# A hybrid scan layer on eight cores: the chunk-state products from float32 operands to fp32r high and low parts

## The chip, the cores and the metric

The program runs on one Trainium2 chip, on 8 cores (two dies of four). Every core runs the same program on its own slice of the tokens; nothing is exchanged between cores. The time of a run is the device time of the slowest core in microseconds (us). On each core TensorE (PE in the profile) multiplies, VectorE (DVE), ScalarE (ACT) and GpSimd (POOL) work on tiles, and SyncE (SP) issues most DMAs; engines wait for each other through semaphores.

## The reference, cut to what matters

One layer of a streaming encoder: a Mamba-2 scan branch and a window-attention branch share an input projection, are gated and merged, and a convolutional feed-forward (FFN) follows. The scan's state, which the change is about:

```
# per chunk; x, B, C after the causal convolution and SiLU
acs = cumsum(dt * A)
y = einsum(decay * (C . B), x) + einsum(C, h) * exp(acs)
xt = x * exp(acs[-1] - acs)
h = h * exp(acs[-1]) + einsum('blgn,blgrp->bgrpn', B, xt)
```

There are 8 groups with 4 heads of 64 channels each, and a state of 128 per head. 512 prompt tokens go to seven cores, the 32 tokens of the second request group to the eighth. Inputs, weights and results are float32.

## The kernel before

**Tiling.** Each core takes a window of 512 tokens (`WIN`, four tiles `TT` of 128) that ends with its own ones, and computes the scan's group over that window, so no state passes between cores. Activations lie with channels on partitions; a projection tile is 128 channels by 512 tokens. The projections are made from fp32r parts: the weights `w` and the activations `h` are split in a high and a low part, and three products (high.high, high.low, low.high; lines L441 to L443) add up in PSUM. ScalarE makes the high parts (L359), VectorE the low ones (L367, the value less its high part).

**Stages.** The prologue norms the window; then come keys, values and the first projections, the query and z products, and from about 141 us the scan, one group after the other; after it the gates, the three output products, and from 403 us the FFN. In the scan, loop pass `g` (1 to 7) projects the four tiles of group `g` (X0, X1, B, C) and finishes group `G = g - 1`; group 7 is finished behind the loop, between units of the gate weights.

**Order.** All five engines have their program written out by hand, and each runs its own in order. In a loop pass TensorE runs: projection of X0 (`weights_by_tokens`), `turn_group(G)` (transposes of B, X0, X1 of group G to tokens on partitions, L1546, the decay sums and the C.B product, L1549 to L1552), the projection of X1, `state(G)`, `scores(G)` (attention), the projection of B, C's transpose, a quarter of the modulation weights (L495), `outputs(G)` (L1576, L1579), `turn_probs(G)` (L1587), another piece of modulation, `values(G)` (L1596). `turn_group` waits for the previous group's y (`y_ready`, VectorE L1235), its probabilities (`p_t_read`), and SiLU of the group's tiles.

**The state products.** `turn_group` leaves B in PSUM bank 3 and x in banks 4 and 5. ScalarE copies B to `b_tok` (L823) and goes on with the exponentials of the decays (L826) and `take_conv(g, X0)` (L654, L753, L754), the copies out of PSUM that start the convolution of the next X0. VectorE makes `x_w`, x times its decay to the end of the window (two instructions, L1178), and `x_dt` and `x_d` (L1184); then it goes on with `convolve(g, X0)` (L1093, L1095). `state(G)` (L1560) multiplies `b_tok` and `x_w` for the four token tiles in float32: tiles 0 to 2 into one half of bank 3, the last tile into the other. VectorE adds the halves up in `states` (L1204 to L1208).

**The convolution chain.** For X0, X1 and B in turn: ScalarE's `take_conv`, VectorE's `convolve`, ScalarE's tanh (L764), VectorE's SiLU (L1106). Between them lie the softmax (L1213 to L1223 on VectorE, L833 to L840 on ScalarE) and the splits of the next group's weights. VectorE's last work on a group is `scan_output` (L1230 to L1235), which makes y.

Of the kernel before, what the change touches and what calls it, by code (L numbers as in the profile page):

```python
# [15 lines left out]
F32 = mybir.dt.float32  # L16
F32R = mybir.dt.float32r
# [101 lines left out]
def build(nc, i, o):  # L119
# [8 lines left out]
    with top:  # L128
# [71 lines left out]
        x_w = sb("x_w", [P, TT, GC])  # L200
        b_tok = sb("b_tok", [P, WIN])
# [34 lines left out]
        p_t = sb("p_t", [P, 2, KEYS], F32, g_st)  # L236

        key_mask, dt_rows = pr[:, 0, :], dec[:].rearrange("p h t -> p (h t)")
        z_rest_th = b_tok
# [28 lines left out]
        bank_done = sem("bank_done")  # L268

# [265 lines left out]
        with nc.Block(no_gpsimd_drain=True) as block:  # L535
# [114 lines left out]
            def _(act):  # L650
# [169 lines left out]
                def turned_group(G):  # L820

                    act.wait_ge(group_turned, G + 1)
                    act.activation(b_tok[:], psum[:, 3, :], ACT.Copy).then_inc(b_read, 1)  # L823
                    if G >= 1:
                        act.wait_ge(y_done, G)
                    act.activation(dec[:, :, Q0:], psum[:, 6, 0:HPG * QT].rearrange("p (h t) -> p h t", h=HPG), ACT.Exp).then_inc(dec_exp, 1)  # L826

# [29 lines left out]
                for g in range(1, GROUPS):  # L857
                    G, s, p = g - 1, 3 * g, G_P + PER_GROUP * g
                    turned_group(G)
                    take_conv(g, X0, w_used, s + 1)  # L860
# [25 lines left out]
                turned_group(G)  # L886
                exponentials(G)
# [107 lines left out]
            def _(dve):  # L995
# [174 lines left out]
                def turned_group(G):  # L1170
# [4 lines left out]
                    for t in range(2):  # L1175
                        hs = slice(HPG * G + 2 * t, HPG * G + 2 * t + 2)
                        cs = slice(P * t, P * (t + 1))
                        dve.tensor_tensor(x_w[:, :, cs].rearrange("p i (h d) -> p i h d", d=HD),  # L1178
                                          psum[:, 4 + t, :].rearrange("p (i h d) -> p i h d", i=TT, d=HD),
                                          bcast(w_end[:, :, hs], HD), ALU.mult)  # L1180
# [5 lines left out]
                    ins.then_inc(x_read, 1)  # L1186
# [38 lines left out]
                def scan_output(G):  # L1225
# [3 lines left out]
                    dve.wait_ge(x_read, G + 1)  # L1229
# [32 lines left out]
                turned_group(G)  # L1262
                decay_weights(G)
# [151 lines left out]
            def _(pe):  # L1415
# [138 lines left out]
                def state(G):  # L1554

                    pe.wait_ge(b_read, G + 1)
                    pe.wait_ge(x_read, G + 1)
                    for n in range(TT):
                        a = 0 if n < TT - 1 else GC
                        mm = pe.matmul(psum[:, 3, a:a + GC], b_tok[:, P * n:P * (n + 1)], x_w[:, n, :], start=n in (0, TT - 1),  # L1560
                                       stop=n >= TT - 2)
                    mm.then_inc(state_done, 1)

                def scores(j):
                    pe.wait_ge(x_read, j + 1)
# [350 lines left out]
```

## Time and profile before

| | |
|---|---|
| time before, median of 2 runs | 523.07 us (522.83 to 523.31) |
| the profiled execution's own time | 522.32 us |
| its span, slowest core (core 4) | 520.5 us |
| spans of the eight cores | 500.6 to 520.5 us |
| TensorE busy in the span | 491.5 us (94%) |
| VectorE, ScalarE, GpSimd busy | 264.5 (51%), 197.6 (38%), 32.5 us (6%) |
| float32 state products (L1560) | 64 passes, 15.2 us |

Shares of the whole span mix stages with different limits; a stage has to be read in its own stretch. A timeline row gives the start in us from the span's first instruction, the length in us, engine, line, operation and tiles, and in brackets how long the engine sat idle before it and who released it. Matmul records overlap, as each is longer than the distance to the next.

### The profile page before, as it was taken

How to read it: one execution, taken by the hardware profiler on the slowest of the kernel's cores; microseconds unless marked ns; L12 is line 12 of the kernel's file. 1: busy time of each engine (PE TensorE's matmuls, PEld its weight loads, DVE VectorE, ACT ScalarE, POOL GpSimd, SP SyncE). 2: the span in 40 equal slices, each digit the busy share in tenths (PEclk: the TensorE clock that was granted, in tenths of full speed). 3: DMA queues.
4: the chain of work that ended last, by engine and by line, in shares of the span. 5: the costliest groups of instructions: out<-in, count | busy, mean ns of one | idle time of the engine just before them, and what ended most of it. 6: DMA issues, size and time to landing. Idle time of an engine off the chain costs nothing.

```text
span 520.5 us, 9751 instructions; the slowest of 8 cores (500.6 to 520.5 us)
## 1 busy us (share of the span) xinstructions
PE 491.5 (94%) x4052; PEld 288.4 (55%) x4052; DVE 264.5 (51%) x563; ACT 197.6 (38%) x428; POOL 32.5 (6%) x56
## 2 busy tenths in 40 slices
PE   1977999999999999999999999999999999999994
PEld 0445674334677777777777774446555223334552
DVE  3525452750787878787878785431125012233303
ACT  4433334422855555555555535251024011123211
POOL 1001000010202010101010111000000000000000
PEclk9898999999999999999999999999999888888887
DMA  8994989999957172727274717999999999999500
GB/s 239 327 317 151 305 284 313 323 343 298 317 207 249 56 248 56 227 78 224 81 211 133 204 60 222 337 335 340 348 320 334 332 339 339 320 337 348 195 1 26
DMA packets 22236, 126.54 MB, mean 243 GB/s; under 512 B 2912, under 2 KB 5600, under 8 KB 9264
## 3 DMA queue, kind: packets, MB, share of 16 engines
q1 hardware_dynamic: 20864, 122.14, 72.2%
q10 hardware_dynamic: 1328, 3.77, 2.5%
q8 instruction: 32, 0.52, 0.4%
q14 instruction: 12, 0.10, 0.1%
HBM read 124.18 MB, written 1.73 MB: 242 GB/s over the span
## 4 chain that ended last, share of the span: by engine, by line
PE 89%; DVE 4%; ACT 3%; DMA 2%; issue 1%; DVEq 0%; SPq 0%; ACTq 0%
PE psum L452 38%; PE psum L441 7%; PE psum L443 7%; PE psum L442 7%; PE psum L1560 3%; PE psum L495 3%; PE psum L1546 2%; DMA x_win<-in_x 2%; PE psum L507 2%; PE psum L428 1%; PE psum L1569 1%; PE psum L1740 1%; PE psum L1579 1%; PE psum L416 1%; PE psum L429 1%; PE psum L430 1%
## 5 line engine op out<-in xcount | busy, mean ns | idle before, releaser
L441 PE MATMUL psum<-hp_hi,w_hi 128*128 128x512 f32 x168 | 66.8, 398 | 0.2 <-DVE w_lo L367 0.2
L443 PE MATMUL psum<-hp_hi,w_lo 128*128 128x512 f32 x168 | 65.6, 390 | 0.0
L442 PE MATMUL psum<-hp_lo,w_hi 128*128 128x512 f32 x168 | 65.5, 390 | 0.0
L452 PE MATMUL psum<-raw_w,own 128*32 128x512 f32 x504 | 55.9, 594 | 0.2 <-ACT part L654 0.2
L1095 DVE SCALAR_TENSOR_TENSOR cv<-raw_c,rest_c,cv 128x512 f32<-128x512 f32 x72 | 54.1, 752 | 2.6
L452 PE MATMUL psum<-raw_w,hn 128*32 128x512 f32 (+1 forms) x384 | 47.1, 653 | 0.0
L441 PEld LDWEIGHTS psum<-hp_hi,w_hi 128*128 128x128 f32 x168 | 31.6, 188 | 7.4 <-issue 1.0
L443 PEld LDWEIGHTS psum<-hp_hi,w_lo 128*128 128x128 f32 x168 | 31.5, 188 | 6.8
L442 PEld LDWEIGHTS psum<-hp_lo,w_hi 128*128 128x128 f32 x168 | 31.6, 188 | 5.9
L452 PEld LDWEIGHTS psum<-raw_w,own 128*32 128x32 f32 x504 | 15.6, 110 | 34.2 <-issue 33.5
L764 ACT ACTIVATE th<-cv 128x512 f32<-128x512 f32 x24 | 15.2, 631 | 42.2 <-DVE cv L1095 42.1
L367 DVE TENSOR_TENSOR w_lo<-raw_w,w_hi 128x1024 fp32r<-128x1024 f32 x24 | 29.9, 1249 | 1.0 <-ACT w_hi L359 1.0
L452 PEld LDWEIGHTS psum<-raw_w,hn 128*32 128x32 f32 x384 | 13.3, 122 | 30.5 <-issue 30.4
L1428 PE MATMUL psum<-mod,ones 128*128 128x512 f32 x24 | 14.5, 752 | 10.9 <-DMA x_win<-in_x 10.9
L359 ACT ACTIVATE w_hi<-raw_w 128x1024 fp32r<-128x1024 f32 x24 | 24.4, 1045 | 0.0
L452 PE MATMUL psum<-raw_more,hn 128*32 128x512 f32 (+1 forms) x192 | 22.7, 634 | 0.0
L636 POOL TENSOR_TENSOR mod<-mod,part 128x512 f32<-128x512 f32 x8 | 11.5, 1443 | 147.9 <-ACT part L654 147.9
L1369 DVE COPY ev<-psum 32x512 f32<-32x512 f32 (+1 forms) x9 | 5.7, 637 | 29.1 <-PE psum L452 28.9
L452 PE MATMUL psum<-raw_w,f_t 128*32 128x256 f32 x288 | 19.7, 437 | 0.0
L754 ACT ACTIVATE cv<-psum,rest_c 128x512 f32<-128x512 f32 x24 | 18.9, 789 | 0.0
L1379 DVE TENSOR_TENSOR g_raw<-g_raw,rest_c 128x8 f32<-128x8 f32 (+1 forms) x6 | 1.0, 169 | 34.8 <-ACT g_cv L976 34.8
L1093 DVE TENSOR_TENSOR raw_c<-raw_c,rest_c 128x3 f32<-128x3 f32 x24 | 3.9, 162 | 28.6 <-ACT cv L754 28.6
(280 smaller groups left out, 796.8 us busy)
## 6 DMA issues: line engine op xcount, KB each, us to landing
raw_w<-in_o SPq DMA_DIRECT2D x51, 1024.0 KB, 17.2
raw_w<-in_ada SPq DMA_DIRECT2D x16, 1024.0 KB, 7.6
raw_more<-in_o SPq DMA_DIRECT2D x16, 1024.0 KB, 19.1
raw_w<-in_pro SPq DMA_DIRECT2D x8, 1024.0 KB, 15.5
raw_w<-in_w SPq DMA_DIRECT2D x8, 1024.0 KB, 10.7
raw_w<-in_w SPq DMA_DIRECT2D x8, 512.0 KB, 8.7
raw_w<-in_o SPq DMA_DIRECT2D x4, 768.0 KB, 18.9
raw_more<-in_o SPq DMA_DIRECT2D x4, 768.0 KB, 21.9
```

Of the source, the lines that this page charges most:

```text
L359: act.activation(w_hi[s % SPLITS][:], raw, ACT.Copy).then_inc(w_hi_done, 1)
L367: dve.tensor_tensor(w_lo[s % SPLITS][:], raw, w_hi[s % SPLITS][:].bitcast(F32), ALU.subtract).then_inc(w_lo_done, 1)
L441: pe.matmul(bank(p), wh, hp_hi[:, k, 0:WIN], start=k == 0, stop=False)
L442: pe.matmul(bank(p), wh, hp_lo[:, k, 0:WIN], start=False, stop=False)
L443: mm = pe.matmul(bank(p), wl, hp_hi[:, k, 0:WIN], start=False, stop=k == KB - 1)
L452: mm = pe.matmul(psum[OQ * q:OQ * (q + 1), banks[r], 0:width], x[:, k, OQ * rows_of:OQ * (rows_of + 1)], raw[:, at + width * chunk:at + wi ...
L495: mm = pe.matmul(out[32 * q:32 * q + 32, :], c_pad[:, 4 * u + q, 31 - j:63 - j], raw_of(("ada", m))[:, ADA_W * q:ADA_W * (q + 1)], start=f ...
L754: act.activation(out[:, 0:length], bank(p)[:, end - length:end], ACT.Identity, bias=cpar[:, t, TAPS:TAPS + 1], scale=cpar[:, t, TAPS - 1:T ...
L764: act.activation(th[n % 2][:, 0:length], out[:, 0:length], ACT.Tanh).then_inc(conv_tanh, 1)
L1095: ins = dve.scalar_tensor_tensor(out=out[:, 0:length], in0=raw[:, a + k:a + k + length], scalar=cpar[:, t, k:k + 1], in1=out[:, 0:length], ...
L1428: pe.matmul(psum[:, bank_, :], ones[:], mod[:], start=True, stop=True)
L1560: mm = pe.matmul(psum[:, 3, a:a + GC], b_tok[:, P * n:P * (n + 1)], x_w[:, n, :], start=n in (0, TT - 1), stop=n >= TT - 2)
```

## The change

The four float32 products of `state(G)` become twelve fp32r products: for every token tile high.high, high.low and low.high, with B's high and low part (`b_hi`, `b_lo`) and those of the weighted x (`x_hi`, `x_lo`). ScalarE's copy of B now writes `b_hi` instead of `b_tok`, and a new copy of 1024 columns, `weighted_high`, makes `x_hi` from `x_w`; it waits for both halves of `x_w`. VectorE makes `b_lo` at the end of `turned_group` from PSUM and `b_hi`, and `x_lo` in the new `weighted_low` from `x_w` and `x_hi`. `x_read` and `b_read` count two per group; the new semaphore `state_lo` tells TensorE that `x_lo` is there. `x_lo` and `b_hi` lie where `x_w` and `b_tok` lay.

```
@@ ScalarE, turned_group and the loop @@
-                    act.activation(b_tok[:], psum[:, 3, :], ACT.Copy).then_inc(b_read, 1)
+                    act.activation(b_hi[:], psum[:, 3, :], ACT.Copy).then_inc(b_read, 1)
...
+                def weighted_high(G):
+                    act.wait_ge(x_read, 2 * G + 1)
+                    act.activation(x_hi[:], x_w[:], ACT.Copy).then_inc(b_read, 1)
...
                     turned_group(G)
+                    weighted_high(G)
                     take_conv(g, X0, w_used, s + 1)
@@ VectorE, turned_group and the loop @@
-                        dve.tensor_tensor(x_w[:, :, cs].rearrange("p i (h d) -> p i h d", d=HD),
+                        ins = dve.tensor_tensor(x_w[:, :, cs].rearrange("p i (h d) -> p i h d", d=HD),
...
+                    ins.then_inc(x_read, 1)
...
-                    ins.then_inc(x_read, 1)
+                    dve.wait_ge(b_read, 2 * G + 1)
+                    dve.tensor_tensor(b_lo[:], psum[:, 3, :], b_hi[:].bitcast(F32), ALU.subtract).then_inc(x_read, 1)
+
+                def weighted_low(G):
+                    dve.wait_ge(b_read, 2 * G + 2)
+                    dve.tensor_tensor(x_lo[:], x_w[:], x_hi[:].bitcast(F32), ALU.subtract).then_inc(state_lo, 1)
...
                     turned_group(G)
+                    weighted_low(G)
                     convolve(g, X0)
@@ TensorE, state @@
-                    pe.wait_ge(b_read, G + 1)
-                    pe.wait_ge(x_read, G + 1)
+                    pe.wait_ge(x_read, 2 * G + 2)
+                    pe.wait_ge(state_lo, G + 1)
                     for n in range(TT):
                         a = 0 if n < TT - 1 else GC
-                        mm = pe.matmul(psum[:, 3, a:a + GC], b_tok[:, P * n:P * (n + 1)], x_w[:, n, :], start=n in (0, TT - 1),
-                                       stop=n >= TT - 2)
+                        c = slice(P * n, P * (n + 1))
+                        out = psum[:, 3, a:a + GC]
+                        pe.matmul(out, b_hi[:, c], x_hi[:, n, :], start=n in (0, TT - 1), stop=False)
+                        pe.matmul(out, b_hi[:, c], x_lo[:, n, :], start=False, stop=False)
+                        mm = pe.matmul(out, b_lo[:, c], x_hi[:, n, :], start=False, stop=n >= TT - 2)
                     mm.then_inc(state_done, 1)
```

Both `weighted_high` and `weighted_low` are called in the same way for the last group, behind the loop, where `exponentials` and `decay_weights` follow them.

On ScalarE, the start of a loop pass before (the names behind "waits" are semaphores):

```order
L823 ACTIVATE b_tok<-psum 128x512 [waits group_turned]
L826 ACTIVATE dec<-psum 128x4x80 [waits y_done]
L654 ACTIVATE raw_c<-psum 128x512 [waits w_used,convolved]
L753 ACTIVATE last<-psum 128x3
L754 ACTIVATE cv<-psum,rest_c 128x512
```

And with the change:

```order
L828 ACTIVATE b_hi<-psum 128x512 [waits group_turned]
L831 ACTIVATE dec<-psum 128x4x80 [waits y_done]
L836 ACTIVATE x_hi<-x_w 128x1024 [waits x_read]
L659 ACTIVATE raw_c<-psum 128x512 [waits w_used,convolved]
L758 ACTIVATE last<-psum 128x3
L759 ACTIVATE cv<-psum,rest_c 128x512
```

One copy of 1024 columns stands between the decays and the copies that start X0's convolution.

On VectorE, the same place before:

```order
L1178 TENSOR_TENSOR x_w<-psum,w_end 128x4x128 [waits y_done,group_turned]
L1178 TENSOR_TENSOR x_w<-psum,w_end 128x4x128
L1184 TENSOR_TENSOR x_dt<-psum,dt 128x256
L1184 TENSOR_TENSOR x_d<-psum,rest_c 128x256
L1093 TENSOR_TENSOR raw_c<-raw_c,rest_c 128x3 [waits proj_free]
L1095 SCALAR_TENSOR_TENSOR cv<-raw_c,rest_c,cv 128x512 [waits dve_s] x3
```

And with the change:

```order
L1190 TENSOR_TENSOR x_w<-psum,w_end 128x4x128 [waits y_done,group_turned]
L1190 TENSOR_TENSOR x_w<-psum,w_end 128x4x128
L1197 TENSOR_TENSOR x_dt<-psum,dt 128x256
L1197 TENSOR_TENSOR x_d<-psum,rest_c 128x256
L1200 TENSOR_TENSOR b_lo<-psum,b_hi 128x512 [waits b_read]
L1205 TENSOR_TENSOR x_lo<-x_w,x_hi 128x1024 [waits b_read]
L1105 TENSOR_TENSOR raw_c<-raw_c,rest_c 128x3 [waits proj_free]
L1107 SCALAR_TENSOR_TENSOR cv<-raw_c,rest_c,cv 128x512 [waits dve_s] x3
```

Two instructions stand ahead of the convolution of X0; everything behind keeps its order.

## Rows read from the trace of the kernel before

**Rows 1.** Table of stretches (us busy of PE, PEld, DVE, ACT, POOL; granted clock; DMA)

```profile
194.00:220.00 26.00, 26.00 (x146) 19.79 (x146) 21.73 (x42) 14.32 (x33) 2.80 (x3) 1.00 0.50 144
403.00:408.00 5.00, 5.00 (x49) 1.58 (x52) 0.56 (x1) 1.20 (x2) 0.00 (x0) 1.00 1.03 321
408.00:413.00 5.00, 5.00 (x44) 1.43 (x40) 0.00 (x0) 0.00 (x0) 0.00 (x0) 0.82 0.97 328
```

**Rows 2.** List of waits, 141 to 326 us: total, times, longest

```profile
ACT th L764 <- DVE cv L1095: 36.6, 15, 2.6
DVE raw_c L1093 <- ACT cv L754: 17.5, 21, 2.4
```

**Rows 3.** Timeline of ScalarE, one group: start, length, engine, line, tiles [idle before]

```profile
193.97 0.60 ACT L823 ACTIVATE b_tok<-psum 128x512 f32<-128x512 f32 x1 [1.83 <-PE psum L1552]
194.46 0.43 ACT L826 ACTIVATE dec<-psum 128x320 f32<-128x320 f32 x1
194.78 0.60 ACT L654 ACTIVATE raw_c<-psum 128x512 f32<-128x512 f32 x1
...
198.70 0.63 ACT L764 ACTIVATE th<-cv 128x512 f32<-128x512 f32 x1 [2.59 <-DVE cv L1095]
199.54 0.60 ACT L654 ACTIVATE raw_c<-psum 128x512 f32<-128x512 f32 x1 [0.20 <-PE psum L443]
...
212.87 1.05 ACT L359 ACTIVATE w_hi<-raw_w 128x1024 fp32r<-128x1024 f32 x1
```

**Rows 4.** Timeline of VectorE, the same group

```profile
193.97 1.29 DVE L1178 TENSOR_TENSOR x_w<-psum,w_end 128x512 f32<-128x512 f32 x2 [1.24 <-PE psum L1552]
...
195.50 0.41 DVE L1184 TENSOR_TENSOR x_d<-psum,rest_c 128x256 f32<-128x256 f32 x1
196.14 0.16 DVE L1093 TENSOR_TENSOR raw_c<-raw_c,rest_c 128x3 f32<-128x3 f32 x1 [0.23 <-ACT cv L754]
...
206.52 1.22 DVE L367 TENSOR_TENSOR w_lo<-raw_w,w_hi 128x1024 fp32r<-128x1024 f32 x1
...
213.20 1.27 DVE L1093 TENSOR_TENSOR raw_cc<-raw_cc,rest_c 128x3 f32<-128x3 f32 x1
...
217.51 0.42 DVE L1235 SCALAR_TENSOR_TENSOR y<-y_new,y 128x256 f32<-128x256 f32 x1
...
220.32 0.69 DVE L1178 TENSOR_TENSOR x_w<-psum,w_end 128x512 f32<-128x512 f32 x1 [1.25 <-PE psum L1552]
```

**Rows 5.** Timeline of TensorE, the same group

```profile
199.28 1.89 PE L1560 MATMUL psum<-x_w,b_tok 128*128 128x256 f32 x8
201.10 0.92 PE L1569 MATMUL psum<-k_t,q_t 64*128 64x384 f32 x4
...
218.34 1.47 PE L1546 MATMUL psum<-first_c,cv 128*128 128x128 f32 x12
...
219.79 0.31 PE L1550 MATMUL psum<-m_lo,gt_r 128*128 128x320 f32 x1
219.94 0.34 PE L1552 MATMUL psum<-cv_c,cv 128*128 128x80 f32 x2
```

**Rows 6.** Timeline of all engines ahead of the first group's turn

```profile
138.30 0.68 DVE L1161 SCALAR_TENSOR_TENSOR y<-b_tok,y 128x512 f32<-128x512 f32 x1
...
139.24 0.63 PE L1546 MATMUL psum<-first_c,cv 128*128 128x128 f32 x4 [0.38 <-DVE y L1161]
```

**Rows 7.** Timeline of GpSimd, the group of 193.97

```profile
194.69 0.72 POOL L628 TENSOR_TENSOR m_lo<-rest_c,da_lo 128x320 fp32r<-128x320 f32 x1
213.05 1.40 POOL L636 TENSOR_TENSOR mod<-mod,part 128x512 f32<-128x512 f32 x1 [17.64 <-ACT part L654]
```

**Rows 8.** Timeline of all engines, last group

```profile
325.76 1.29 DVE L1178 TENSOR_TENSOR x_w<-psum,w_end 128x512 f32<-128x512 f32 x2 [2.44 <-PE psum L1552]
...
328.36 1.99 PE L1560 MATMUL psum<-x_w,b_tok 128*128 128x256 f32 x8
```

**Rows 9.** Timeline of TensorE, start of the FFN products

```profile
403.00 9.56 PE L452 MATMUL psum<-raw_w,hn 128*32 128x512 f32 x80
```

More of the change, by code:

```diff
@@ L199, in build @@
             rt = sb("rt", [P, 4, QH * ROT], F32, st)
-        x_w = sb("x_w", [P, TT, GC])
-        b_tok = sb("b_tok", [P, WIN])
+        with ExitStack() as st:
+            x_w = sb("x_w", [P, TT, GC], F32, st)
+            z_rest_th = sb("z_rest_th", [P, WIN], F32, st)
+        x_lo = sb("x_lo", [P, TT, GC], F32R)
+        b_hi = sb("b_hi", [P, WIN], F32R)
+        b_lo = sb("b_lo", [P, WIN], F32R)
         with ExitStack() as st:
@@ L236, in build @@
         p_t = sb("p_t", [P, 2, KEYS], F32, g_st)
+        x_hi = sb("x_hi", [P, TT, GC], F32R, g_st)
         key_mask, dt_rows = pr[:, 0, :], dec[:].rearrange("p h t -> p (h t)")
-        z_rest_th = b_tok
         g_st.close()
@@ L268, in build @@
         bank_done = sem("bank_done")
+        state_lo = sem("state_lo")
         (c_tanh, mod_read, kv_hi_done, squared, rooted, shift_masked, h_hi, w_hi_done, proj_free, dt_read, softplus, a_ready,
@@ L886, in _ @@
                 turned_group(G)
+                weighted_high(G)
                 exponentials(G)
@@ L1177, in turned_group @@
                         cs = slice(P * t, P * (t + 1))
-                        dve.tensor_tensor(x_w[:, :, cs].rearrange("p i (h d) -> p i h d", d=HD),
+                        ins = dve.tensor_tensor(x_w[:, :, cs].rearrange("p i (h d) -> p i h d", d=HD),
                                           psum[:, 4 + t, :].rearrange("p (i h d) -> p i h d", i=TT, d=HD),
-                                          bcast(w_end[:, :, hs], HD), ALU.mult)
+                                                bcast(w_end[:, :, hs], HD), ALU.mult)
+                    ins.then_inc(x_read, 1)
                     hs = slice(HPG * G, HPG * (G + 1))
@@ L1228, in scan_output @@
                     dve.wait_ge(y_done, G + 1)
-                    dve.wait_ge(x_read, G + 1)
+                    dve.wait_ge(x_read, 2 * (G + 1))
                     link(dve, dve.tensor_tensor(per_head(y_new[:]), per_head(psum[:, 4, 0:GC]),
@@ L1262, in _ @@
                 turned_group(G)
+                weighted_low(G)
                 decay_weights(G)
@@ L1554, in state @@
                 def state(G):
-                    pe.wait_ge(b_read, G + 1)
-                    pe.wait_ge(x_read, G + 1)
+                    pe.wait_ge(x_read, 2 * G + 2)
+                    pe.wait_ge(state_lo, G + 1)
                     for n in range(TT):
                         a = 0 if n < TT - 1 else GC
-                        mm = pe.matmul(psum[:, 3, a:a + GC], b_tok[:, P * n:P * (n + 1)], x_w[:, n, :], start=n in (0, TT - 1),
-                                       stop=n >= TT - 2)
+                        c = slice(P * n, P * (n + 1))
[3 more added lines that the diff above has]
+                        mm = pe.matmul(out, b_lo[:, c], x_hi[:, n, :], start=False, stop=n >= TT - 2)
                     mm.then_inc(state_done, 1)
                 def scores(j):
-                    pe.wait_ge(x_read, j + 1)
+                    pe.wait_ge(x_read, 2 * (j + 1))
                     pe.wait_ge(dec_exp, j + 1)
```

## The prediction

> **What bounds the kernel now.** I read the table of stretches first, because the busy shares of a whole span mix stages. In the stretch of one group of the scan, 194 to 220 us, TensorE is busy 26.00 of 26.00 us, VectorE 21.73 and ScalarE 14.32, at a granted clock of 1.00 [rows 1]. TensorE sets the pace there, and by shares alone VectorE has 4.3 us and ScalarE 11.7 us to spare in each group. The list of waits corrects that picture: ScalarE waited 36.6 us for VectorE's convolutions and VectorE 17.5 us for ScalarE's copies, between 141 and 326 us [rows 2]. The two hand work to and fro, so their idle time is a chain's own waiting and not room for more work. The timelines of the two engines were read next, to see where that chain ends relative to TensorE.
>
> For the group that is turned at 193.97: ScalarE copies B (193.97), takes the exponentials and then the next convolution's input (194.78) [rows 3]; VectorE weights x (193.97 to 195.26), makes two small products (to 195.91), adds three columns at 196.14 and with that starts the convolution of tile X0, when ScalarE's copies are there [rows 4]. The chain runs on through the tanh at 198.70, the copy of X1 at 199.54, the scores, the copies of B and C, and ends in the y product at 217.51, done at 217.93 [rows 3, 4]. TensorE's transposes of the next group, which wait for that y, start at 218.34 [rows 5]. How long TensorE takes to start after a y that is last shows at the first group: y done at 138.30 + 0.68 = 138.98, transposes at 139.24, so 0.26 us [rows 6]. Without a wait of its own, TensorE would start at 218.34 anyway; y is early by 218.34 - 0.26 - 217.93 = **0.15 us**. That is all the slack of the chain in a group of 26.35 us (193.97 to the next turn at 220.32, the group's spacing).
>
> **The change part by part.** *TensorE.* The four float32 products of a group are eight passes in the trace, from 199.28 to 201.10, where the next product starts: 1.82 us [rows 5]. They become twelve fp32r passes of 256 columns. No row has that form. From below: an fp32r pass of 320 columns took 219.94 - 219.79 = 0.15 us, so by columns 0.12, and twelve 1.44 us. From above: a pass of now takes 1.82 / 8 = 0.23, and twelve of them 2.7 us. I take 0.12, since the 320 columns are the nearer row in type and width; with a tenth of a microsecond for the seam to the next product, 1.5 us, a gain of 0.3 us per group, and at worst a loss of 0.9.
>
> The rows show a load of weights hidden behind the running pass: eight passes follow each other in 1.82 us, each with 128x128 weights of its own. The Trainium skill, "TensorE: Matmul & The Clock Gate", part 3 ("The mechanism", what overlaps and what doesn't), states that a weight load overlaps a running matmul only when its row group differs. By that sentence none of the twelve loads, all of 128 rows, would be hidden, and the passes would be near the upper bound; the trace speaks against it, and the rival on dear passes below has its time.
>
> *ScalarE.* The copy of B only changes its target. The copy x_hi is new: 128x1024 to fp32r, the form of the weights' high part at 212.87, which took 1.05 us [rows 3]. It waits for both halves of x_w, done at 193.97 + 1.29 = 195.26 [rows 4], and stands in the queue ahead of the copy of X0. With 0.03 us for the signal it runs from 195.29 to 196.34. Instructions on ScalarE that wait for nothing start about 0.10 before the previous record ends (the copy at 194.78 follows exponentials that end at 194.89), so the copy of X0 starts at 196.24 instead of 194.78: **1.46 us later**. Behind it wait VectorE's convolution and everything after.
>
> *VectorE.* Two new instructions ahead of the convolution. b_lo reads one PSUM tile and one SBUF tile, 128x512, like one half of x_w: 0.65 to 0.69 us (two in 1.29). x_lo has the form of the weights' low part, 1.22 us [rows 4]. From the end of x_d, 195.91, less the usual overlap of 0.08: b_lo 195.83 to 196.52, x_lo from 196.44 (x_hi is there at 196.34) to 197.66. The convolution could start at 197.58 by VectorE itself, and at 196.14 + 1.46 = 197.60 by ScalarE's copies. The two paths tie, so shortening one alone would give nothing back, and neither b_lo nor x_lo is a cost on top.
>
> *What the chain absorbs.* The tanh moves from 198.70 to 200.16. Behind it the copy of X1 had waited for TensorE: it started at 199.54, while the tanh ended at 199.33 and would have let it start at 199.23 [rows 3]. That gives back 0.31 us, and 1.46 becomes 1.15. From there to y each step waits for the step before it on the other engine, so the 1.15 stays. Two checks. The addition on GpSimd at 213.05 holds VectorE's three-column addition at 213.20 for 1.27 us, while the same addition took 0.16 at 196.14 [rows 4, 7]; this hold moves along with the copy that triggers it and falls on one VectorE instruction as it does now. GpSimd's two small products end at 194.69 + 0.72 = 195.41 [rows 7], before x_lo begins at 196.44, so x_lo is not held.
>
> *What TensorE then waits for.* y comes at 217.93 + 1.15 = 219.08, and the transposes start 0.26 later, at 219.34, instead of 218.34: **1.0 us per turn**. TensorE's own 0.3 us is lost in that wait. The state product itself would not wait in the loop: x_lo ends at 197.66 and TensorE comes at 199.28. The loop has seven such turns, to groups 1 to 7: 7.0 us.
>
> *The last group* has one unit of the gate weights between its turn and its state product, instead of 5 us of projections. VectorE starts at 325.76, and TensorE's state product at 328.36 [rows 8]. x_w ends at 327.05, x_hi at 328.13, x_lo at 329.38, and with 0.1 for the wake-up TensorE starts at about 329.5: 1.1 later, less the 0.3 saved: 0.8 us.
>
> *The sum:* 7.0 + 0.8 = 7.8 us. Nothing later gives it back, because TensorE is busy without a wait for DMA in the stages that follow and its work only shifts. The profiled execution took 522.32 us (span 520.5, 1.8 outside it), 0.75 below the median of 523.07. The same sum on the median gives **530.9 us**, 1.5% slower.
>
> **The rivals.** *Cover (not slower).* The chain's delay is hidden, and TensorE alone counts. For it: the idle shares, 4.3 and 11.7 us per group [rows 1]. It decides where the delay stays below 0.31 + 0.15 = 0.46 us of the 1.46, which needs both the copy x_hi and the pair b_lo, x_lo to cost a third of what their forms took. Then 8 x 0.3 = 2.4 us are saved: 520.7.
>
> *Partial cover.* The delay is partly absorbed in a place I read as chained, such as the 0.2 to 2.4 us waits for copies: half a microsecond less per turn, 7 x 0.5 = 3.5, gives 527.4.
>
> *Dear passes.* Each pass takes 0.23, because its load isn't hidden behind 256 columns. TensorE then comes 0.9 later to the turn, at 219.24, which the chain's 219.34 still covers; only the last group shows the difference of 0.9 + 0.3 = 1.2 more, 532.1.
>
> *Held low parts (slower by more than 2%).* x_lo has two SBUF inputs, as the addition that GpSimd held. If GpSimd's small products came over 1 us later after the turn, x_lo would be held by up to their 0.72 us: 8 x 0.72 = 5.8 more, 536.7. The start at 194.69 speaks against it [rows 7].
>
> *The clock.* It falls from 1.00 to 0.82 between 403:408 and 408:413, after the FFN products began at 403.00 [rows 1, 9]. I take the fall as tied to that stage, so it shifts along. If it came at 408 by the time, 7.8 us of work would move under 0.82 and take 7.8 x 0.22 = 1.7 more: 532.6.
>
> **How the numbers follow.** The forecast as worked out, 530.9 with about 1.5 us to either side: 0.62. Cover 0.08, partial cover 0.12, dear passes 0.06, held low parts 0.05, the clock 0.07. The range runs from 526.0, which takes in the partial cover, to 534.0, where dear passes and the clock come together (533.8); it leaves out the cover and the held parts. About 2% (10.5 us, 533.5) is what a measurement of this kernel can tell from no change. Slower by more than that: the held parts and the upper ends of forecast, dear passes and clock, 0.14. Faster by 2% needs something unseen: 0.01. The rest, 0.85, is within 2%.
>
> **What would show it.** Right: x_hi starts 1.3 us after a turn and takes 1.05; the convolution of X0 starts 3.6 us after the turn instead of 2.2; TensorE is idle for about 1 us ahead of the transposes of each group with VectorE's y as releaser; turns stand 27.35 us apart instead of 26.35; the state product takes 1.5 us; the stages after 345 us keep their lengths. Wrong: turns that stay 26.35 apart or come closer, a state product of over 2.2 us, an x_lo that takes over 1.3 us, or a wait at the probabilities' products that is longer than the one for y.

## The result and the profile after

The changed kernel took **530.52 us** (median of 11 executions, 528.12 to 566.73) where the kernel before took 523.31 (10 executions, 521.75 to 524.47): a ratio of 1.018, with an interval of 1.010 to 1.027. So it is slower; whether by more than 2% the interval leaves open. The executions differ in which cores run at a granted clock of 0.81 and from when, so beside these medians the text compares the length of a turn (from one group's first x_w row to the next group's) and the spans of cores whose clock stayed full.

The profiled execution after took 529.12 us, 6.80 more than the 522.32 before. Its span is 527.0 us on core 2, 7.2 more than the 519.8 of the same core before. Group by group, the table of stretches shows it first (columns as in [rows 1]; a turn, then the start of the FFN products):

```profile
195.50:222.65 27.15, 26.52 (x152) 20.18 (x152) 23.26 (x45) 15.19 (x35) 2.79 (x3) 1.00 0.45 140
409.00:414.00 5.00, 5.00 (x49) 1.76 (x51) 0.56 (x1) 1.61 (x3) 0.00 (x0) 1.00 1.05 344
414.00:419.00 5.00, 5.00 (x44) 1.45 (x40) 0.00 (x0) 0.00 (x0) 0.00 (x0) 0.82 0.95 310
```

In a turn at full clock TensorE is now busy 26.52 of 27.15 us; it was busy all of the time before [rows 1]. VectorE does 23.26 us of work, 1.5 more. So TensorE waits. For whom, the list of waits says, 142 to 332 us on core 2 (it answers to [rows 2]):

```profile
ACT th L769 <- DVE cv L1107: 45.0, 21, 2.6
...
PE psum L1620 <- ACT p_t L855: 4.4, 7, 0.6
...
PEld psum L1567 <- issue: 3.0, 7, 1.2
```

Once in each of seven turns the products of the probabilities with the values wait for ScalarE's p_t. The load of weights for the next group's transposes (PEld, L1567) waits seven times too; the kernel before has that wait once, 0.8 us long. Its row names no releaser, but the timelines show that y comes last there, and where the delay comes from. The timeline of ScalarE, core 2, the group turned at 195.49 (it answers to [rows 3]):

```profile
195.49 0.60 ACT L828 ACTIVATE b_hi<-psum 128x512 fp32r<-128x512 f32 x1 [1.68 <-PE psum L1573]
196.82 1.07 ACT L836 ACTIVATE x_hi<-x_w 128x1024 fp32r<-128x1024 f32 x1 [0.40 <-DVE x_w L1190]
197.78 0.58 ACT L659 ACTIVATE raw_c<-psum 128x512 f32<-128x512 f32 x1
...
202.22 0.58 ACT L659 ACTIVATE raw_c<-psum 128x512 f32<-128x512 f32 x1
...
213.75 0.60 ACT L855 ACTIVATE p_t<-psum 128x480 f32<-128x480 f32 x1
```

VectorE in the same group (it answers to [rows 4]), and GpSimd's addition:

```profile
195.49 1.29 DVE L1190 TENSOR_TENSOR x_w<-psum,w_end 128x512 f32<-128x512 f32 x2 [1.09 <-PE psum L1573]
...
197.36 0.68 DVE L1200 TENSOR_TENSOR b_lo<-psum,b_hi 128x512 fp32r<-128x512 f32 x1
197.96 1.21 DVE L1205 TENSOR_TENSOR x_lo<-x_w,x_hi 128x1024 fp32r<-128x1024 f32 x1
199.12 0.16 DVE L1105 TENSOR_TENSOR raw_c<-raw_c,rest_c 128x3 f32<-128x3 f32 x1
...
213.62 3.24 DVE L1107 SCALAR_TENSOR_TENSOR cv<-raw_c,rest_c,cv 128x512 f32<-128x512 f32 x3
...
219.98 0.42 DVE L1254 SCALAR_TENSOR_TENSOR y<-y_new,y 128x256 f32<-128x256 f32 x1
...
222.63 0.69 DVE L1190 TENSOR_TENSOR x_w<-psum,w_end 128x512 f32<-128x512 f32 x1 [1.09 <-PE psum L1573]
...
214.92 1.39 POOL L641 TENSOR_TENSOR mod<-mod,part 128x512 f32<-128x512 f32 x1 [17.98 <-ACT part L659]
```

TensorE in the same group (it answers to [rows 5]; of the twelve passes the first three and the last stand here, and of the weight loads that of the transposes):

```profile
200.81 0.28 PE L1583 MATMUL psum<-x_hi,b_hi 128*128 128x256 f32 x1
200.93 0.28 PE L1584 MATMUL psum<-x_lo,b_hi 128*128 128x256 f32 x1
201.04 0.28 PE L1585 MATMUL psum<-x_hi,b_lo 128*128 128x256 f32 x1
...
202.11 0.28 PE L1585 MATMUL psum<-x_hi,b_lo 128*128 128x256 f32 x1
202.32 0.92 PE L1593 MATMUL psum<-k_t,q_t 64*128 64x384 f32 x4
...
211.73 1.06 PE L1611 MATMUL psum<-first_c,pr 128*128 128x128 f32 x6
...
214.41 0.64 PE L1620 MATMUL psum<-p_t,k_sb 128*64 128x80 f32 x12 [0.63 <-ACT p_t L855]
...
220.59 1.29 PEld L1567 LDWEIGHTS psum<-first_c,cv 128*128 128x128 f32 x12 [0.26 <-issue]
220.62 1.50 PE L1567 MATMUL psum<-first_c,cv 128*128 128x128 f32 x12
```

Read from the turn: the next turn follows 222.63 - 195.49 = 27.14 us later, against 26.35 before. The twelve passes take 202.32 - 200.81 = 1.51 us, one every 0.12. The wait at the values is 0.63 us. The row of the next group's transposes bears none, but their weights are loaded 0.26 us late, at 220.59, and they start 0.22 us after y is done at 220.40. For comparison, the rows of the kernel before at the same places (core 4, the group turned at 193.97):

```profile
210.42 0.83 PE L1587 MATMUL psum<-first_c,pr 128*128 128x128 f32 x6
...
212.18 0.64 PE L1596 MATMUL psum<-p_t,k_sb 128*64 128x80 f32 x12
```

Measured from each turn, the values' products started 18.21 us in before and 18.92 after; the transposes 24.37 and 25.13. From the values to the transposes it is 6.16 before and 6.21 after. TensorE is 0.31 us early after the state, loses that and another 0.7 over the probabilities' transposes (1.06 us for six where 0.83 was enough) and the values, and some 0.05 at y.

The last group (TensorE and VectorE, core 2; it answers to [rows 8, 9]):

```profile
331.31 1.29 DVE L1190 TENSOR_TENSOR x_w<-psum,w_end 128x512 f32<-128x512 f32 x2 [2.32 <-PE psum L1573]
...
335.14 0.36 PE L1583 MATMUL psum<-x_hi,b_hi 128*128 128x256 f32 x1 [1.16 <-DVE x_lo L1205]
...
409.42 1.06 PE L457 MATMUL psum<-raw_w,hn 128*32 128x512 f32 x8
```

The state starts 3.83 us after the turn (2.60 before), and the FFN products 78.11 (77.24 before): 0.87 more.

### The profile page after: what moved, and what is told of

Same layout as the page of the kernel before. It is cut to its first block, busy times and chain, and to the rows that moved or that the text cites. A ratio compares the mean times of both kernels' runs of the same rounds, so it can differ in the third digit from the quotient of the medians.

```text
span 527.0 us, 9839 instructions; the slowest of 8 cores (508.3 to 527.0 us)
## 1 busy us (share of the span) xinstructions
PE 490.6 (93%) x4084; PEld 288.3 (55%) x4084; DVE 276.8 (53%) x579; ACT 204.3 (39%) x436; POOL 32.5 (6%) x56
## 4 chain that ended last, share of the span: by engine, by line
PE 64%; DVE 19%; ACT 10%; issue 4%; DMA 2%; DVEq 0%; SPq 0%; ACTq 0%
PE psum L457 37%; DVE cv L1107 5%; PE psum L446 2%; PE psum L1567 2%; PE psum L447 2%; PE psum L448 2%; DVE x_w L1190 2%; DMA x_win<-in_x 2%; ACT cv L759 2%; DVE x_lo L1205 2%; ACT pr L843 2%; PE psum L512 2%; ACT raw_c L659 1%; PE psum L433 1%; PE psum L1764 1%
## 5 line engine op out<-in xcount | busy, mean ns | idle before, releaser
L1107 DVE SCALAR_TENSOR_TENSOR cv<-raw_c,rest_c,cv 128x512 f32<-128x512 f32 x72 | 60.5, 841 | 2.6
L1449 PE MATMUL psum<-mod,ones 128*128 128x512 f32 x24 | 13.2, 694 | 11.8 <-DMA x_win<-in_x 11.8
L1118 DVE SCALAR_TENSOR_TENSOR cv<-th,cv 128x512 f32<-128x512 f32 x24 | 16.5, 688 | 1.7 <-ACT th L769 1.6
```

The source lines that it names most:

```text
L1107: ins = dve.scalar_tensor_tensor(out=out[:, 0:length], in0=raw[:, a + k:a + k + length], scalar=cpar[:, t, k:k + 1], in1=out[:, 0:length], ...
L1118: dve.scalar_tensor_tensor(out=out[:, 0:length], in0=th[n % 2][:, 0:length], scalar=1.0, in1=out[:, 0:length], op0=ALU.add, op1=ALU.mult). ...
L1449: pe.matmul(psum[:, bank_, :], ones[:], mod[:], start=True, stop=True)
```

## The experiments

The table gives, for each run, the length of a turn on a core with full clock (distance between starts of the first x_w row) and the median span of the cores with full clock, over all executions with their number. The kernel before ran beside them on each chip: 505.6 us (50 cores) beside the runs from no low parts to the fourth pass, 505.2 (106) beside the three moves, their control, the scores ahead at the end and the changed kernel's second run, 504.8 (62) beside the rest. Spans scatter by some 3 us around their median, in part ahead of the scan: the first turn came 139 to 146 us after a core's first instruction. Turns of one run differ by some 0.1 where the table says no more.

```
run                      turn, us                   span, us (cores)
before                   26.35                      see above
after, second run        27.15                      510.0 (49)
no low parts             27.14                      510.1 (28)
passes alone             26.21                      502.6 (26)
high part twice          28.24                      518.5 (26)
fourth pass              27.15                      510.3 (18)
three moves              26.84, 6th 27.19, 7th 26.09   508.0 (30)
three moves, before      26.35                      503.8 (20)
scores ahead at end      26.84, 6th 27.19, 7th 26.09   508.6 (54)
B ahead                  26.03, 6th 26.39, 7th 26.07   502.4 (38)
B ahead's order, before  26.35                      504.7 (48)
X0 first                 26.42                      506.4 (4)
small addition           27.05, 7th 26.82           508.6 (20)
```

**No low parts.** Theory: the copy of X0, held up by ScalarE's x_hi, sets the loss, and VectorE's low parts lie beside it. Rival: VectorE's 1.9 us of added work does. The passes here multiply the high parts three times over, so the states are not the reference's.

```diff
-dve.tensor_tensor(b_lo[:], psum[:, 3, :], b_hi[:].bitcast(F32), ALU.subtract).then_inc(x_read, 1)
-dve.tensor_tensor(x_lo[:], x_w[:], x_hi[:].bitcast(F32), ALU.subtract).then_inc(state_lo, 1)
+ins.then_inc(x_read, 1)
...
-pe.wait_ge(state_lo, G + 1)
+pe.wait_ge(b_read, 2 * G + 2)
```

> Leaves out VectorE's two low parts (b_lo, x_lo); the twelve passes stay, but multiply high parts only, so the states lack their low products. Theory (the chain: x_hi on ScalarE ahead of the copy of X0 and the low parts on VectorE ahead of the convolution tie, so either alone delays the convolution by 1.46 us): turns still about 27.1 us apart, the last group about 1 us shorter, time +5 to +6 us over before, close to 529. Rival (VectorE's 1.9 us of added work per group is the price): turns back at about 26.2, time 522 to 523.

Measured: 27.14 us a turn; 513.45 us against 511.26 as medians, 1.006 (1.001 to 1.010) by executions at full clock, less than the 5 to 6 us expected. From the first turn to the end of the span, without what lies ahead of the scan, the full-clock cores took 366.0 to 367.8 us against 360.9 to 362.0 in the profile before, and there the 5 to 6 us are. VectorE with nothing to do in front of the convolution of X0 (timeline, core 4):

```profile
197.15 0.16 DVE L1105 TENSOR_TENSOR raw_c<-raw_c,rest_c 128x3 f32<-128x3 f32 x1 [1.68 <-ACT cv L759]
```

It waits 1.68 us for ScalarE and starts 3.63 after the turn at 193.52, where the changed kernel starts too (199.12 - 195.49). The tie that the prediction read is there: taking one side away gives nothing back in the loop. What it does give back is the last group, where the state starts 2.60 after the turn instead of 3.83.

**Passes alone.** x_w is written as fp32r at once, x_hi and the low parts are left out, and the passes multiply the high parts three times; the states are not the reference's. It asks what the passes are worth without any work for their inputs.

```diff
-x_w = sb("x_w", [P, TT, GC], F32, st)
+x_w = sb("x_w", [P, TT, GC], F32R, st)
...
-act.activation(x_hi[:], x_w[:], ACT.Copy).then_inc(b_read, 1)
-dve.tensor_tensor(x_lo[:], x_w[:], x_hi[:].bitcast(F32), ALU.subtract).then_inc(state_lo, 1)
```

> The twelve fp32r passes alone: VectorE writes x_w straight as fp32r, ScalarE's x_hi and VectorE's low parts are left out, so the states lack their low products. Theory (passes of 0.12 us, 0.3 us saved per group, but the chain that ends in y has only 0.15 us of slack): turns about 26.2 us apart, time 1 to 1.5 us below before, about 522. Rival (a pass with 256 columns is dear or the product's type costs something elsewhere): at or above the time before. Rival (TensorE alone sets the pace): turns 26.04, 2.4 us below before.

Measured: 517.17 us against 511.26 as medians, 0.993 (0.987 to 0.999) by executions at full clock, and 26.21 us a turn: 0.14 less than before, though TensorE has 0.3 less to do. The chain to y is then late instead, and the transposes start 0.21 after y; 0.14 is the slack of 0.15 that the prediction worked out from the rows, or 0.19 with a start 0.22 after y.

**High part twice.** ScalarE makes x_hi a second time, so that another 1.06 us stands in front of the copy of X0.

```diff
 act.wait_ge(x_read, 2 * G + 1)
+act.activation(x_hi[:], x_w[:], ACT.Copy).then_inc(c_tanh, 1)
+act.wait_ge(c_tanh, G + 2)
 act.activation(x_hi[:], x_w[:], ACT.Copy).then_inc(b_read, 1)
```

> The changed kernel with ScalarE's copy x_hi made twice in a row, which adds about 1.0 us to ScalarE in each group and nothing elsewhere. Theory (the chain is what the time hangs on): each turn 1.0 us further apart, 28.1 to 28.2, and 1.0 in the last group, so 7.5 to 8 us over the changed kernel, about 538. Rival (the time went into TensorE's passes or the clock, ScalarE has 12 us to spare per group): no change against the changed kernel, 530.5.

Measured: 28.24 us a turn. The medians are 526.38 us against 511.26; by the executions with full clock on all cores it is 523.1 against 510.5, a ratio of 1.025. Timeline of ScalarE, core 4, a turn at 201.40 whose next is at 229.64:

```profile
202.72 1.06 ACT L836 ACTIVATE x_hi<-x_w 128x1024 fp32r<-128x1024 f32 x1 [0.40 <-DVE x_w L1192]
203.82 1.06 ACT L838 ACTIVATE x_hi<-x_w 128x1024 fp32r<-128x1024 f32 x1
204.78 0.58 ACT L659 ACTIVATE raw_c<-psum 128x512 f32<-128x512 f32 x1
```

The copy of X0 is another 1.09 us late (3.38 after the turn instead of 2.29), and the turn is 1.09 longer: once the slack is used up, a microsecond in front of that copy is a microsecond of the turn.

**Fourth pass.** The low by low product is added to each tile, sixteen passes instead of twelve.

```diff
-mm = pe.matmul(out, b_lo[:, c], x_hi[:, n, :], start=False, stop=n >= TT - 2)
+pe.matmul(out, b_lo[:, c], x_hi[:, n, :], start=False, stop=False)
+mm = pe.matmul(out, b_lo[:, c], x_lo[:, n, :], start=False, stop=n >= TT - 2)
```

> The changed kernel with a fourth pass per token tile (low times low), sixteen instead of twelve, 0.47 us more on TensorE per group. Theory (TensorE waits about 1 us per turn for the chain): the added passes vanish in that wait in the seven turns, which stay 27.15 apart, and show only in the last group: 0.5 us over the changed kernel, about 531. Rival (TensorE's own work sets the time of the changed kernel): 8 x 0.47 = 3.8 us more, about 534.3.

Measured: 27.15 us a turn, unchanged, with a state of 1.98 us; the full-clock cores' spans are 510.3. So 0.47 us on TensorE cost nothing in a turn at full clock: TensorE does not set it in the changed kernel. In the last group, from the turn to the FFN, they show: 78.6 us instead of 78.11.

**Small addition.** The list of waits names p_t at the values, the prediction y at the transposes. GpSimd's addition delays y alone (it comes after p_t), so it tells them apart. This run leaves 511 of its 512 columns out; the conditioning sums, and what follows from them, are not the reference's.

```diff
-pool.tensor_tensor(mod[:], mod[:], part[:], ALU.add).then_inc(mod_added, 1)
+pool.tensor_tensor(mod[:, 0:1], mod[:, 0:1], part[:, 0:1], ALU.add).then_inc(mod_added, 1)
```

> The changed kernel, of whose additions to the conditioning sums on GpSimd only the first of 512 columns is left, so that the sums are not made; VectorE is then not held during the convolution of B (0.91 us) and y is ready 0.9 us earlier. If TensorE waits at the products of the probabilities, as the trace of the changed kernel reads: 27.10 us a turn, 0.05 less. If it waits for y, as the prediction had it: 26.3 to 26.4 us a turn.

Measured: 27.05 us (26.82 in the seventh). VectorE and TensorE, core 5, the turn at 195.28 (its next is at 222.32):

```profile
213.41 2.33 DVE L1107 SCALAR_TENSOR_TENSOR cv<-raw_c,rest_c,cv 128x512 f32<-128x512 f32 x3
218.85 0.42 DVE L1254 SCALAR_TENSOR_TENSOR y<-y_new,y 128x256 f32<-128x256 f32 x1
...
214.19 0.64 PE L1620 MATMUL psum<-p_t,k_sb 128*64 128x80 f32 x12 [0.63 <-ACT p_t L855]
...
220.34 1.47 PE L1567 MATMUL psum<-first_c,cv 128*128 128x128 f32 x12
```

The convolution of B loses its hold, 3.24 to 2.33, and y is there 1.07 us ahead of the transposes instead of 0.22; the late load of their weights is gone, and the turn gains 0.1. The wait at the values is untouched, 0.63. So the values alone hold a turn at 27.05, and y, which came last before, only added the 0.1 beyond that.

**Three moves.** If the wait is a chain's, another order on the two engines should remove it with all the added work still there. VectorE takes the maxima of the scores ahead of the states; ScalarE makes one high part of the weights later and reads p_t ahead of C. The same moves in the kernel before are the control.

```diff
-states(G)
-silu(g, X1)
 score_maxima(G)
+states(G)
+silu(g, X1)
...
-split_hi(act, s + 4)
 exponentials(G)
+split_hi(act, s + 4)
 probabilities(G)
 take_conv(g, B_, w_used, s + 3)
-take_conv(g, C_, c_turned, g + 1)
 turned_probs(G)
+take_conv(g, C_, c_turned, g + 1)
```

> The changed kernel with three moves in a turn of the loop: VectorE takes the maxima of the scores ahead of the new states (about 1.3 us earlier), ScalarE makes the second high part of the weights behind the exponentials and not ahead of them, and it reads the turned probabilities before it copies C. The products of the state stay in three passes. Theory (the 0.8 us a turn is TensorE waiting for the chain maxima, exponentials, probabilities, values and for y, which the copy of X0 made late by 1.5 us): the copy of B starts about 1 us earlier, no wait at the values and the probabilities is left, and a turn falls from 27.15 to TensorE's own work: 26.35 before less the 0.30 saved at the state, 26.05 to 26.2 us. The last group is as in the changed kernel (state 3.8 us after its products, 177.4 us to the end). In all 6.5 to 7.7 us less than the changed kernel. Rival (the passes themselves, or the engines' added work, cost a turn its time whatever the order): a turn stays at 26.9 to 27.2 us.

> The same three moves in the kernel before, whose state products are float32. Theory: there TensorE waits for nothing but 0.1 us or so in a turn, so the order gives nothing: 26.25 to 26.35 us a turn, against 26.05 to 26.2 in the run with the three passes; what the passes save then shows as some 0.2 to 0.3 us a turn between the two. Rival (the order itself is what makes a turn shorter): 26.05 or less here too.

Measured: a median of 528.47 us against 530.74 beside it, and 26.84 us in five turns, 27.19 in one, and 26.09 in the last alone. In five of seven turns 0.31 us went where 0.95 to 1.1 was expected, so the theory as it stood, that these moves leave no wait, fell short. The timelines of TensorE, ScalarE and VectorE (core 2, the turn at 196.54) say why:

```profile
214.65 0.64 PE L1621 MATMUL psum<-p_t,k_sb 128*64 128x80 f32 x12
221.37 1.50 PE L1568 MATMUL psum<-first_c,cv 128*128 128x128 f32 x12 [0.40 <-issue]
...
214.02 0.57 ACT L855 ACTIVATE p_t<-psum 128x480 f32<-128x480 f32 x1
...
220.73 0.42 DVE L1255 SCALAR_TENSOR_TENSOR y<-y_new,y 128x256 f32<-128x256 f32 x1
```

The wait at the values is almost gone (they start 18.11 after the turn instead of 18.92), and TensorE now waits ahead of the transposes, which begin 0.22 after y is done (221.15), as in the changed kernel. y came only 0.30 earlier (24.61 after the turn instead of 24.91), and the turn fell by the same 0.31. What made the sixth turn longer was not tried. The control stayed at 26.35, so the order itself is worth nothing where TensorE sets the turn.

**Scores ahead at the end.** The same kernel, and in the last group TensorE takes the scores ahead of the state.

```diff
 gate_unit(2)
-state(G)
 scores(G)
+state(G)
```

> The reordered changed kernel, and in the last group TensorE takes the scores ahead of the state's products, so that they stand in the time in which the low part of x is made. Theory: the state's passes there begin 1.0 us and more after the scores begin, TensorE doesn't wait there, and the stretch from the last turn to the end falls from 177.4 to 176.1 to 176.5 us; turns as in the run with the three moves; 1.0 us less in all than that run and 1.5 to 3 us less than the kernel before. Rival (the wait at the state in the last group is hidden behind the chain of the probabilities and of y): 177.4 stays.

Measured: from the last turn to the FFN products 76.73 us, against 78.10 in the changed kernel and 77.24 before; the wait for the low part is filled with the scores. The stretch from there to the end was between 176.2 and 178.8 us on the full-clock cores, wider than expected, and the median span, 508.6, is not below the 508.0 of the run with three moves: the FFN's start is where this shows, the end of the span does not tell.

**B ahead.** ScalarE copies B ahead of the probabilities and splits weights after p_t; VectorE splits after the convolution of C. Again with a control.

```diff
 exponentials(G)
-split_hi(act, s + 4)
-probabilities(G)
 take_conv(g, B_, w_used, s + 3)
-turned_probs(G)
+probabilities(G)
 take_conv(g, C_, c_turned, g + 1)
+turned_probs(G)
+split_hi(act, s + 4)
...
 inverse_sums(G)
-split_lo(dve, s + 4)
 convolve(g, B_)
 convolve(g, C_)
+split_lo(dve, s + 4)
```

> The run with the scores ahead at the end, with one more move in a turn: ScalarE copies B ahead of the probabilities and makes the second high part of the weights after it has read the turned probabilities, and VectorE makes that weights' low part after the convolution of C. In the run with three moves the probabilities' reading began 0.2 us late, since the copy of B stood before it, and y was ready 0.4 us late; only the last turn, in which no weights are split, took 26.09 us. Theory (these queue places alone are left): the copy of B starts at 13.8 us of the turn and not at 16.3, y is ready by 23.5, all seven turns take 26.1 us, and the stretch up to the first transposes of the last stage is 2.4 us shorter than before (seven turns by 0.26, 0.5 in the last group). Rival (a turn without the splits is shorter for another reason, such as the work that stands in place of a projection in the last turn): 26.4 and more in the first six turns, 26.1 in the last.

> The same order as in the run with B ahead, in the kernel before, with its float32 state products. Theory (in the kernel before TensorE's own work sets a turn): 26.25 to 26.35 us a turn as before, and 2.6 us from the last turn to the scores; so the three passes under this order are worth 0.2 to 0.3 us a turn and no more. Rival (the order is worth as much without the passes): 26.1 us or less.

Measured: 26.03 us a turn (the sixth 26.39; the last 26.07), 0.32 less than before, which is the state's own gain. VectorE, TensorE and ScalarE, core 4, the turn at 193.89 and its next:

```profile
216.97 0.42 DVE L1255 SCALAR_TENSOR_TENSOR y<-y_new,y 128x256 f32<-128x256 f32 x1
219.92 0.69 DVE L1191 TENSOR_TENSOR x_w<-psum,w_end 128x512 f32<-128x512 f32 x1 [1.39 <-PE psum L1574]
...
211.79 0.64 PE L1621 MATMUL psum<-p_t,k_sb 128*64 128x80 f32 x12
217.94 1.47 PE L1568 MATMUL psum<-first_c,cv 128*128 128x128 f32 x12
...
207.72 0.60 ACT L659 ACTIVATE raw_c<-psum 128x512 f32<-128x512 f32 x1 [0.41 <-PE psum L448]
```

y is done 0.55 us ahead of the transposes, the copy of B waits for TensorE and no longer the other way round, and neither place shows a wait. The control, with the same order and float32 products, stayed at 26.35. In the sixth turn VectorE's state sum began 0.3 us later than in the others; why was not tried. The medians of all executions are 528.71 us against 531.75 beside it and 529.22 for the control. On full-clock cores the span is 502.4 us, 2.4 under the 504.8 before, as large as expected and still below what a whole-kernel time can tell.

**X0 first.** The same work as in the changed kernel, but X0 is copied ahead of x_hi and convolved ahead of x_lo; the scores come first on TensorE.

```diff
-weighted_high(G)
 take_conv(g, X0, w_used, s + 1)
+weighted_high(G)
...
-weighted_low(G)
 convolve(g, X0)
+weighted_low(G)
...
-state(G)
 scores(G)
+state(G)
```

> The changed kernel with the copy of X0 again ahead of x's high part on ScalarE, the convolution of X0 ahead of x's low part on VectorE, and TensorE taking the scores ahead of the state's products, which gives the low part time; the same work otherwise. Theory (the copy of X0, 1.46 us late, is what delays the chain): the copy of X0 is at 0.8 us of the turn as before, the convolution of X1 starts some 0.65 us later than before and not 1.16, and a turn takes 26.8 to 26.9 us. Rival (the amount of added work on the two engines, not its place, sets the loss): 27.15.

Measured: 26.42 us a turn, below the expected 26.8 to 26.9. The copy of X0 is at 0.81 again; VectorE, core 0, the turn at 195.16:

```profile
197.62 0.15 DVE L1105 TENSOR_TENSOR raw_c<-raw_c,rest_c 128x3 f32<-128x3 f32 x1
200.05 1.22 DVE L1205 TENSOR_TENSOR x_lo<-x_w,x_hi 128x1024 fp32r<-128x1024 f32 x1
202.47 0.15 DVE L1105 TENSOR_TENSOR raw_c<-raw_c,rest_c 128x3 f32<-128x3 f32 x1
```

X1's convolution starts 7.31 us after the turn, 0.38 behind the kernel before (6.93) where I had reckoned 0.65. The place of the two instructions, with the scores ahead of the state, was worth 0.73 of the 0.80 us; the scores ahead alone, in the loop, were not run.

**The changed kernel again**, beside the kernel before on another chip.

> The changed kernel once more, beside the kernel before on the same chip: 27.15 us a turn, and from 1.012 to 1.022 of the time before by the undisturbed executions (7 turns of 0.80 us and 0.8 us in the last group are 6.4 us, of some 511 us).

Measured: 27.15 us a turn. The medians of all executions, 529.19 us against 530.74, are taken up in the last section. By executions at full clock on all cores it is 515.0 against 510.3 (two each), 1.009: less than the 1.012 expected. From the first turn to the end of the span the full-clock cores took 367.3 to 368.6 us, against 360.9 to 361.7 in the control of the three moves on the same chip, so in the profiled executions the 6.4 us of the sum are there. The shortfall of the others should then lie ahead of the first turn; no trace of them shows it.

## Why the prediction was right or wrong

**The time** came out near the forecast, 530.52 us against 530.9, in part by luck: seven turns gave 1.4 us less than the sum had, and 0.7 us that the sum did not have made up for half of it. The path was right; one term was mis-sized, and a second branch of the path, which TensorE meets first, was missing.

**The passes** were right: 0.12 us each, 1.51 together, 0.31 less per group. The rule of the Trainium skill that the prediction weighed ("TensorE: Matmul & The Clock Gate", part 3, "The mechanism": a weight load overlaps a running matmul only when its row group differs) did not hold for these passes: each loads 128 rows of weights, and they follow each other every 0.12 us. Dear passes are excluded.

**The delay of the chain** was right to a few hundredths. x_hi started 1.33 us after the turn and took 1.07. The convolution of X0 started 3.63 after it (2.17 before), 1.46 later. X1's copy was 1.16 later, 202.22 after 195.49 against 199.54 after 193.97 [rows 3]. The tie with VectorE's low parts is shown on ScalarE's side by the run without them; on VectorE's by the rows, where the convolution follows x_lo without a wait.

**"1.0 us per turn" was mis-sized.** A turn grew by 0.80. The term that failed is GpSimd's hold, which the prediction let move along unchanged. It moved to another instruction: before, it fell on the three-column addition (1.27 instead of 0.16, so 1.11 [rows 4]); after, on the last part of the convolution of B (3.24 instead of 2.33, so 0.91). y came 0.95 later, not 1.15. That is the missing 0.2 us.

**Where TensorE waits** was half right. The prediction had it idle for about 1 us ahead of the transposes, for y. It waits 0.63 us at the products of the probabilities, which the prediction had named as a sign against itself, and there remain 0.26 us at the load of the transposes' weights. The chain splits behind the scores, one branch to p_t and one to y, and the prediction followed one. TensorE meets the other first, so most of the wait stands there, but y still comes last. These are the starts that decide it, in us from the turn (y: its end):

```
run              y done   values   transposes   next turn
before            23.96    18.21      24.37       26.35
passes alone      23.99    17.97      24.20       26.21
after             24.91    18.92      25.13       27.14
high part twice   26.01    20.00      26.22       28.24
three moves       24.61    18.11      24.83       26.84
X0 first          24.19    18.15      24.40       26.42
small addition    23.99    18.91      25.06       27.05
B ahead           23.50    17.90      24.05       26.03
```

In five runs the transposes start 0.21 or 0.22 after y, with three moves as in the changed kernel: there y sets the turn. In the other three they start 6.15 or 6.16 after the values, which is TensorE's own work between the two: in the small addition the values set the turn, before and with B ahead neither branch does. In the changed kernel both branches are late by nearly the same, so earlier p_t gave back only what y gained with it, and earlier y only 0.1.

**The last group** was right: the state starts 1.23 us later against 1.1 predicted, and the FFN 0.87 later against 0.8; the scores placed ahead take that away, so it was the wait for x_lo.

**The sum**: 7 turns by 0.80 and 0.87 are 6.5 us. On cores with full clock the stretch from the first turn to the end grew by 6.4, from 361.0 to 367.4 (medians). Core 2's span grew by 7.2. Of the rest, 0.28 lie ahead of the first turn (141.22 against 140.94) and some 0.4 behind the FFN's start. There the clock fell at 414.3, 4.9 us after that start, and on this core before 7.2 after it; 2.4 us more work at 0.81 fit the 0.4, which no run tested.

**The rivals.** Cover (26.05 a turn) did not come, though the version with B ahead reaches it by order alone. Partial cover came with 0.2 of its 0.5 us a turn, through GpSimd's hold and not through a wait for copies. x_lo took 1.21, so it was not held. The clock fell with the FFN stage in the two profiles compared, as assumed, but not because of that stage alone, as the last section shows.

## What to carry to other kernels

Work moved off the engine that sets the pace is gained only where the chain that it lands in has slack; look at what stands behind it in the queue and not at the idle share. In front of the first copy of the chain x_hi cost 0.80 us a turn; behind that copy, with the scores ahead, 0.07; in front of it again, with the chain shortened further on, nothing, and the turn was 0.32 below the kernel before. Follow every branch of a chain to the bounding engine: the one that shows the longest wait need not be the one that comes last. When a chain and the engine are nearly tied, moving instructions within their queues can be worth more than the change itself, here 1.1 us a turn against 0.3.

## What the runs showed of the hardware

**A turn has the other sign at a low clock.** On the other chips the granted clock of some pairs of cores fell from 1.00, its level of 2.4 GHz, to 0.81, between that and the level of 1.2 GHz, at 126 to 130 us, inside products on TensorE with 32 columns of weights that came without a pause, and came back some 160 us later, so that four whole turns ran under it. The table of stretches, three rows of core 4 of the changed kernel's second run and one of core 2 of the control of B ahead:

```profile
121.00:126.00 5.00, 5.00 (x50) 2.57 (x53) 0.29 (x1) 0.33 (x1) 0.00 (x0) 1.00 1.04 299
126.00:131.00 5.00, 5.00 (x45) 1.30 (x38) 1.31 (x5) 1.41 (x5) 0.00 (x0) 0.84 0.95 270
172.50:202.80 30.30, 30.30 (x153) 23.58 (x152) 22.43 (x45) 15.18 (x35) 2.68 (x3) 0.81 0.45 128
...
173.10:203.80 30.70, 30.70 (x148) 23.44 (x148) 21.07 (x42) 14.00 (x33) 3.24 (x3) 0.81 0.42 131
```

There TensorE is busy for all of the turn, 30.24 us long, while a core with the same clock in the control of B ahead, with float32 products, took 30.73, and so did one in the control of the three moves; the kernel before itself has no trace of its turns at that clock. The state took 2.20 us there and 1.70 with the passes. The rows of the control:

```profile
179.28 2.27 PE L1561 MATMUL psum<-x_w,b_tok 128*128 128x256 f32 x8
181.48 1.08 PE L1570 MATMUL psum<-k_t,q_t 64*128 64x384 f32 x4
```

The slower TensorE covers the whole chain, and the change then gains 0.49 us a turn instead of losing 0.80. The fourth pass, free at full clock, cost 0.52 there (30.76). The spans of such cores, 526.0 us (36 cores) against 527.7 (46), do not settle what that is worth in a whole run: by the turns alone (four and most of a fifth that gain, two and the last group that lose) they should be about equal, and they scatter by more. A time of this kernel is therefore a mixture of two answers, and the medians of the second run, 529.19 us against 530.74, do not show what a turn lost at full clock.

**GpSimd's hold wanders.** The Trainium skill ("SBUF — State Buffer", "Who interferes with whom") says that a VectorE instruction with two SBUF inputs contends with a GpSimd instruction that reads SBUF, and ("Summary: rules for kernel authors") that the second one to issue blocks until the first is done. The rows agree: VectorE's held instruction before ends at 213.20 + 1.27 = 214.47, GpSimd's addition at 213.05 + 1.40 = 214.45 [rows 4, 7]. Which instruction pays, and how much, follows from where the queue stands when the addition starts: 1.11 us before, 0.91 after, and in the run with B ahead none on the convolutions, as the addition then begins behind them, at 212.98. There it is the addition that takes longer, 2.00 us instead of 1.40: VectorE's split of weights, with two SBUF inputs, had begun at 212.60.
